# Reordered opening and last turns, and two FFN units run ahead of the last projection tile, in a streaming Conformer layer on eight cores

### What is the reference?

```python
def trunk_layer(x, kv_past, conv_past, ...):
    z = rmsnorm(x, g_mix) @ w_in
    q, k, v, u = jnp.split(z, [512, 1024, 1536], axis=-1)      # u has 1024 columns
    # frame t reads its own chunk of 64 and the 8 before it, with a clipped relative bias
    o_attn = band_attention(q, k, v, rel_table)
    # GLU -> causal depthwise convolution with 31 taps -> LayerNorm -> swish
    o_conv, new_conv = conformer_conv(u, conv_past, w_dw, b_dw, ln_g, ln_b)
    x = x + jnp.concatenate([o_attn, o_conv], axis=-1) @ w_out
    h = rmsnorm(x, g_ffn)
    x = x + (jax.nn.silu(h @ w_gate) * (h @ w_up)) @ w_down
    return x, new_k, new_v, new_conv
# outputs: rmsnorm(x, g_final), the new keys and values, the last 30 rows of the convolution's input
```

### Which lines change?

In the opening the constants are loaded in two parts (the gains first, the convolution's constants later), the first half of unit 0 is issued from ScalarE's queue, unit 3 is loaded and split earlier, and the norm roots are spread after the fourth unit where it was the third. The halo's splits move behind the first roots on both engines and are spread between the four gates; the fourth gate stands ahead of the negation of unit 10. In the turns the second LayerNorm mean goes from turn 13 to behind turn 14's transposes; the sample's value products go from turns 15 and 16 to turn 16 and behind it, and into another PSUM bank (bank 5); the table for SiLU is loaded in turn 15. After the turns the fourth head pair's value products precede the first parts of the output projection, whose order changes. At the FFN boundary the first two units run on k tiles 0 to 6, then on tile 7; VectorE's list is reordered, and the low halves of units 26, 28 and 30 move from GpSimd to VectorE. The FFN's column mean comes after the third unit. At the end VectorE makes six tiles of y in two operations of three tiles, stored by two transfers.

The diff, cut to its core:

```diff
 RUN_TAPS, TURN_TAPS = 3, 2
-LN_SUM, LN_MEAN, LN_VAR = 7, 9, 13
-SAMPLE_PV = {15: (0, 1), 16: (2, 3)}
+LN_SUM, LN_MEAN, LN_VAR = 7, 9, 14
+X_BANK = 5
 LOG_EXP, SIGMOID, SILU = "natural_log_exp_and_others", "sigmoid_and_others", "silu_and_others"
...
 EARLY_OUT = SLOTS
-X0 = OWN
+POOL_FROM = W_GU + 4
 CAST_FROM, CAST_TO = W_V + 2, W_OUT + SLOTS
...
 def lo_engine(u):
-    return "dma" if cast(u) else "dve" if u % 2 or u < CAST_FROM else "pool"
+    return "dma" if cast(u) else "dve" if u % 2 or u < POOL_FROM else "pool"
...
-        consts_in = sem("consts_in")
+        consts_in, gains_in = sem("consts_in"), sem("gains_in")
         bias_in = [sem(f"bias_in{i}") for i in range(2)]
...
-        Y_DVE = 6
+        Y_DVE, Y_STEP = 6, 3
...
-            sp.dma_start(cst[:, :], consts).then_inc(consts_in, 16)
             sp.dma_start(xu[:, 0:2, :], x_u[:, 0:2, :]).then_inc(xu_in[0], 16)
-            sp.dma_start(w_raw[:, 0, 0:D // 2], w_units[0, :, 0:D // 2]).then_inc(w0_landed, 16)
+            sp.dma_start(cst[:, 0:C_BDW], consts[:, 0:C_BDW]).then_inc(gains_in, 16)
             sp.dma_start(xu[:, 2:4, :], x_u[:, 2:4, :]).then_inc(xu_in[1], 16)
...
             sp.dma_start(xt_own[:, :, :], x_t[:, 3:6, :]).then_inc(xt_in[0], 16)
+            load(3)
             sp.dma_start(xt_s[0:DEC, :], x_t[0:DEC, 6, :]).then_inc(xt_in[1], 16)
+            sp.dma_start(cst[:, C_BDW:C_ALL], consts[:, C_BDW:C_ALL]).then_inc(consts_in, 16)
             sp.dma_start(xh[:, 0:2, :], x_h[:, 0:2, :]).then_inc(xh_in[0], 16)
-            load(3)
-            sp.dma_start(xh[:, 2:4, :], x_h[:, 2:4, :]).then_inc(xh_in[1], 16)
             load(4)
-            for i in range(2, 4):
+            for i in range(1, 4):
                 sp.dma_start(xh[:, 2 * i:2 * i + 2, :], x_h[:, 2 * i:2 * i + 2, :]).then_inc(xh_in[i], 16)
...
             loads(W_OUT + SLOTS, UNITS)
-            for i in range(Y_DVE // 2):
-                sp.wait_ge(y_dve, 2 * i + 2)
-                sp.dma_start(y_out[:, 2 * i:2 * i + 2, :], xu[:, 2 * i:2 * i + 2, PAST:PAST + W]).then_inc(sent, 16)
+            for i in range(Y_DVE // Y_STEP):
+                k0, k1 = Y_STEP * i, Y_STEP * (i + 1)
+                sp.wait_ge(y_dve, i + 1)
+                sp.dma_start(y_out[:, k0:k1, :], xu[:, k0:k1, PAST:PAST + W]).then_inc(sent, 16)
...
             sp.wait_ge(u_sent, 32)
-            sp.wait_ge(sent, 16 * 8)
+            sp.wait_ge(sent, 16 * 7)
...
                         range(KD), ready=split_ready if j == 0 else None).then_inc(unit_done, 1)
-                if j == 2:
+                if j == 3:
                     pe.wait_ge(rcol_ready, 2)
...
-                pe.wait_ge(out_lo, FT - 1)
-                out = o_psum[:, X0 + n * XROWS:X0 + (n + 1) * XROWS]
+                pe.wait_ge(run_evac, RUNS)
+                out = bank(X_BANK)[:, n * XROWS:(n + 1) * XROWS]
                 for j in range(4):
...
                     score(t + 1)
-                for n in SAMPLE_PV.get(t, ()):
-                    weigh_sample(n)
-                if t == LN_VAR:
-                    pe.wait_ge(run_evac, RUNS - 1)
-                    pe.wait_ge(ln_added, FT - 1)
-                    column_mean(bank(4)[:, 0:YW], ones_c, ssum[:, 0:YW]).then_inc(ln_var, 1)
                 if t and pv_pair(t - 1) is not None:
...
                     score_sample(0, FT // 2)
+                if t == NTURN - 1:
+                    weigh_sample(0)
+                    weigh_sample(1)
                 turn(t)
...
                     score_sample(FT // 2, FT)
-            out_part(0, 0, FT - 1)
-            out_part(2, 0, FT - 1)
+                if t == LN_VAR:
+                    pe.wait_ge(run_evac, RUNS - 1)
+                    pe.wait_ge(ln_added, FT - 1)
+                    column_mean(bank(4)[:, 0:YW], ones_c, ssum[:, 0:YW]).then_inc(ln_var, 1)
+            weigh_sample(2)
+            weigh_sample(3)
             weigh(FT - 1)
-            out_part(3, 0, FT - 1)
-            out_part(4, 0, FT - 1)
-            out_part(1, 0, FT - 1)
+            for j in (0, 1, 3, 4, 2):
+                out_part(j, 0, FT - 1)
             for j in range(EARLY_OUT):
...
-            for i in range(2 * FF):
+            def ffn_part(i, k0, k1):
+                n, out = W_GU + i, bank(BANKS[i])[:, 0:W]
+                if k0 == 0:
+                    pe.wait_ge(x1_done, i + 1)
+                    hi_wait(n)
+                for k in range(k0, k1):
+                    pe.wait_ge(fhi, k + 1)
+                    wh = w_hi[:, n % SLOTS, k * P:(k + 1) * P]
+                    pe.matmul(out, wh, f_hi[:, k, :], start=k == 0, stop=False)
+                    pe.wait_ge(flo, k + 1)
+                    pe.matmul(out, wh, f_lo[:, k, :], start=False, stop=False)
+                if k0 == 0:
+                    lo_wait(n)
+                for k in range(k0, k1):
+                    wl = w_lo[:, n % SLOTS, k * P:(k + 1) * P]
+                    last = pe.matmul(out, wl, f_hi[:, k, :], start=False, stop=k == KD - 1)
+                if k1 == KD:
+                    last.then_inc(unit_done, 1)
+            for i in range(2):
+                ffn_part(i, 0, KD - 1)
+            for i in range(2):
+                ffn_part(i, KD - 1, KD)
+            for i in range(2, 2 * FF):
                 f, up = divmod(i, 2)
...
                     pe.wait_ge(ffn_root, 1)
-                def f_ready(k):
-                    pe.wait_ge(fhi, k + 1)
-                    pe.wait_ge(flo, k + 1)
                 project(W_GU + i, bank(BANKS[i % 8])[:, 0:W], lambda k: f_hi[:, k, :], lambda k: f_lo[:, k, :],
-                        range(KD), ready=f_ready if i == 0 else None).then_inc(unit_done, 1)
-                if i == 0:
+                        range(KD)).then_inc(unit_done, 1)
+                if i == 2:
                     pe.wait_ge(sq1_added, KD)
...
+            act.dma_start(w_raw[:, 0, 0:D // 2], w_units[0, :, 0:D // 2]).then_inc(w0_landed, 16)
             act.preload_act_table_set(LOG_EXP)
-            act.wait_ge(consts_in, 16)
+            act.wait_ge(gains_in, 16)
             split_high(0, 0)
...
             highs(1, 3)
-            for t in range(3, VT):
+            for t in range(3, 6):
                 token_squares(t)
+            highs(3, 4)
+            token_squares(6)
             act.wait_ge(squared, 4)
             root(3, 6, P)
-            act.wait_ge(squared, 4)
             root(6, 7, DEC)
...
-            for k in range(0, 4):
-                split_high(k, 1)
-                if k in (0, 2):
-                    highs(3 + k // 2, 4 + k // 2)
             act.wait_ge(spread, 1)
             act.activation(rstd[:, 3 * P:NT], bank(7)[:, 0:NT - 3 * P], ACT.Copy).then_inc(rstd_ready, 1)
+            split_high(0, 1)
+            highs(4, 5)
+            split_high(1, 1)
             gate(0)
-            highs(5, 6)
-            for k in range(4, 7):
+            for k in range(2, 4):
                 split_high(k, 1)
-                if k == 5:
-                    highs(6, 7)
-            highs(7, 8)
+            highs(5, 6)
             gate(1)
+            highs(6, 7)
+            split_high(4, 1)
+            highs(7, 8)
+            split_high(5, 1)
+            gate(2)
             highs(8, 9)
+            split_high(6, 1)
             split_high(7, 1)
             highs(9, 10)
-            gate(2)
-            highs(10, 11)
             gate(3)
             act.preload_act_table_set(LOG_EXP)
-            highs(11, W_QK)
+            highs(10, W_QK)
             for t in range(3):
...
-                return o_psum[half(e), X0:X0 + FT * 40].rearrange(
+                return bank(X_BANK)[half(e), 0:FT * 40].rearrange(
                     "p (n c) -> p n c", c=40)[:, :, e * OWN_S:(e + 1) * OWN_S]
...
                     exponential(t + 1)
+                if t + 2 == NTURN:
+                    act.preload_act_table_set(SILU)
                 if t < SAMPLE_TURN - 2:
...
             last.then_inc(ox_hi, 1)
-            act.preload_act_table_set(SILU)
...
             swish(0)
+            swish(1)
             take_high(FT - 1)
...
             for k in range(FT):
-                if k + 1 < FT:
-                    swish(k + 1)
+                if k + 2 < FT:
+                    swish(k + 2)
                 conv_high(k)
...
-            dve.wait_ge(consts_in, 16)
+            dve.wait_ge(gains_in, 16)
             split_low(0, 0)
...
                 split_low(k, 0)
-            lows(1, 3)
-            for k in range(0, 4):
-                split_low(k, 1)
-                if k in (0, 2):
-                    lows(3 + k // 2, 4 + k // 2)
+            lows(1, 4)
             dve.wait_ge(rstd_ready, 1)
+            dve.wait_ge(consts_in, 16)
             scale_gate(0)
+            split_low(0, 1)
+            lows(4, 5)
             gated(0)
-            lows(5, 6)
-            for k in range(4, 7):
-                split_low(k, 1)
-                if k == 5:
-                    lows(6, 7)
```

(103 more changed lines are left out.)

### Where does the old version spend its time?

How to read it: one execution, slowest core, us unless ns; L and a number is a source line. 1 busy time by engine, 2 the same in 40 slices (tenths; PEclk the granted TensorE clock), 3 DMA queues, 4 the chain that set the end, 5 groups by cost and what they waited for, 6 DMA issues and landing times.

```text
span 438.5 us, 7123 instructions; the slowest of 8 cores (427.3 to 438.5 us)
## 1 busy us (share of the span) xinstructions
PE 397.8 (91%) x2865; PEld 374.4 (85%) x2865; DVE 245.5 (56%) x503; ACT 210.7 (48%) x349; POOL 113.6 (26%) x78
## 2 busy tenths in 40 slices
PE   5879999994999984798997999999999999999991
PEld 4869977794999982387996999999999999999991
DVE  1549589999687863330387344444444444463523
ACT  4496160525576573322465644555444555454431
POOL 1000021211120120000043444444444444444421
PEclk9979999998899999855997999999999999999997
DMA  7994969390987749210073565655556665666613
GB/s 206 323 316 139 305 112 224 71 262 20 235 201 189 217 108 307 82 28 1 15 273 97 152 188 190 191 179 174 181 191 193 186 169 182 220 203 192 197 46 98
DMA packets 22345, 75.23 MB, mean 172 GB/s; under 512 B 3396, under 2 KB 5060, under 8 KB 21800
## 3 DMA queue, kind: packets, MB, share of 16 engines
q1 hardware_dynamic: 17720, 58.77, 42.5%
q0 software_dynamic: 4320, 15.73, 16.2%
q10 hardware_dynamic: 272, 0.27, 0.2%
HBM read 72.56 MB, written 2.45 MB: 171 GB/s over the span
## 4 chain that ended last, share of the span: by engine, by line
PE 66%; DVE 16%; DMA 7%; ACT 5%; issue 3%; SPq 1%; DVEq 0%
DVE y L1088 11%; PE s_psum L482 8%; PE s_psum L483 8%; PE s_psum L487 8%; PE a_psum L482 6%; PE a_psum L483 6%; PE a_psum L487 6%; DMA xt_own<-x_t 3%; PE r_psum L487 3%; PE r_psum L482 3%; DMA w_hi<-w_units 3%; PE r_psum L483 3%; PE s_psum L615 3%; PE o_psum L629 2%; PE o_psum L483 2%
## 5 line engine op out<-in xcount | busy, mean ns | idle before, releaser
L429 POOL TENSOR_TENSOR w_lo<-w_raw,w_hi 128x1024 fp32r<-128x1024 f32 x35 | 88.1, 2516 | 148.8 <-ACT w_hi L771 148.8
L771 ACT ACTIVATE w_hi<-w_raw 128x1024 fp32r<-128x1024 f32 x80 | 84.2, 1053 | 26.4 <-DMA w_raw<-w_units 26.3
L1041 DVE TENSOR_TENSOR w_lo<-w_raw,w_hi 128x1024 fp32r<-128x1024 f32 x46 | 58.0, 1261 | 27.4 <-ACT w_hi L771 24.6
L1088 DVE SCALAR_TENSOR_TENSOR y<-u,cst,y 128x290 f32<-128x290 f32 x120 | 54.6, 512 | 1.0
L482 PE MATMUL s_psum<-f_hi,w_hi 128*128 128x260 f32 x168 | 41.0, 282 | 0.0
L483 PE MATMUL s_psum<-f_lo,w_hi 128*128 128x260 f32 x168 | 41.0, 282 | 0.0
L445 POOL DMA_DIRECT2D w_lo<-w_units x15 | 14.0, 936 | 92.5 <-ACT w_lo L776 92.5
L482 PEld LDWEIGHTS s_psum<-f_hi,w_hi 128*128 128x128 f32 x168 | 31.6, 188 | 0.0
L483 PEld LDWEIGHTS s_psum<-f_lo,w_hi 128*128 128x128 f32 x168 | 31.6, 188 | 0.0
L440 POOL DMA_DIRECT2D w_hi<-w_units x15 | 10.7, 713 | 67.1 <-PE a_psum L487 54.8
L1007 ACT ACTIVATE p_hi<-tmp 128x260 fp32r<-128x260 f32 x22 | 9.3, 422 | 32.8 <-DVE tmp L1316 32.8
(11 more groups left out here) (274 smaller groups left out, 1078.8 us busy)
## 6 DMA issues: line engine op xcount, KB each, us to landing
w_raw<-w_units SPq DMA_DIRECT2D x80, 512.0 KB, 3.6
w_hi<-w_units POOLq DMA_DIRECT2D x15, 512.0 KB, 7.6
w_lo<-w_units POOLq DMA_DIRECT2D x15, 512.0 KB, 8.0
comb<-band_bias SPq DMA_DIRECT2D x8, 640.0 KB, 8.3
xh<-x_h SPq DMA_DIRECT2D x4, 482.0 KB, 17.5
xt_own<-x_t SPq DMA_DIRECT2D x1, 1536.0 KB, 14.5
xt_halo<-x_t SPq DMA_DIRECT2D x1, 1536.0 KB, 11.0
xu<-x_u SPq DMA_DIRECT2D x4, 318.0 KB, 6.9
```

What stands on the lines that cost most here:

```text
L429: pool.tensor_tensor(w_lo[:, n % SLOTS, :], w_raw[:, n % SLOTS, :], w_hi[:, n % SLOTS, :].bitcast(F32), ALU.subtract).then_inc(lo_done["po ...
L771: act.activation(w_hi[:, n % SLOTS, :], w_raw[:, n % SLOTS, :], ACT.Copy).then_inc(hi_done, 1)
L1041: dve.tensor_tensor(w_lo[:, n % SLOTS, :], w_raw[:, n % SLOTS, :], w_hi[:, n % SLOTS, :].bitcast(F32), ALU.subtract).then_inc(lo_done["dve ...
L1088: dve.scalar_tensor_tensor(out=y[:, c, :], in0=u[:, c, t:t + YW], scalar=w, in1=y[:, c, :], op0=ALU.mult, op1=ALU.add).then_inc(tap_done, 1)
```

### How fast was the old version?

| | before |
|---|---|
| time, median of 3 runs | 439.93 us (439.81 to 440.47) |
| profiled execution, own time | 440.26 us |
| span of its slowest core (core 2) | 438.5 us |
| spans of the 8 cores | 427.3 to 438.5 us |
| TensorE busy | 397.8 us, 91% |
| VectorE busy | 245.5 us, 56% |
| ScalarE busy | 210.7 us, 48% |
| GpSimd busy | 113.6 us, 26% |

### What was predicted before the run?

The prediction took TensorE to wait on short chains of the other engines where the change touches; gains of 4.5 + 2 + 4 - 1 + 0.7 = 10.2 us gave 429.7 us, range 425.5 to 434.5.

### Did it help?

Change in run time: -3.1%.

| | before | after |
|---|---|---|
| time, median | 440.2 us (4 runs) | 426.74 us (4 runs, 424.77 to 427.9) |
| ratio | | 0.9692, 95% interval 0.9646 to 0.9739 |
| profiled execution, own time | 440.26 us | 427.9 us |
| spans of the 8 cores | 427.3 to 438.5, mean 434.2 us | 417.0 to 426.1, mean 421.6 us |
| TensorE busy, slowest core | 397.8 us | 392.0 us |

What follows compares the result with a forecast made beforehand.

Steps and rivals of the forecast that it cites:

- Opening, forecast 4.5 us: Before the first score: fourth gate ahead of the negation takes most of VectorE's 5.7 us standstill away, counted as 4.5 us.
- Last turns, forecast 2 us: Around the sample turn: TensorE's 2.6 us squared-sum wait leaves the path, turn 15 loses filling sample products; 2 us gained.
- FFN boundary, forecast 4 - 1 = 3 us: At the FFN boundary: 3.1 us f_lo wait and about 1 us low clock go, 4 us; less 1 us for unit 4.
- The forecast wait of the fifth unit: In the FFN: an earlier unit 4 may wait about 1 us for its weight high half.
- End, forecast 0.7 us: At the kernel's end: two wide multiplications replace six that took 3.11 us, saving 0.7 us.
- The feared other side: Opening and FFN: VectorE overloaded, first score unmoved, FFN units wait for weight halves; about 442 us, slower 0.04.

### Why was the prediction right, and which of its terms missed?

The change was forecast at 429.7 us (range 425.5 to 434.5) and measured at 426.74 us against 440.2 us. The direction and the range held. The forecast gain of 10.2 us was about 3 us too small: its terms for the last turns and for the FFN boundary were too small. On the mean of the cores, where the gain was 12.6 us, they missed by 1.15 and 1.6 us, the opening's term was 1.4 us too large, and 1.0 us more came between the first score and the sample's scores and at the end. That these errors cancel in part is luck.

**Main cause.** TensorE's chain was broken at three places by short waits for other engines, mostly VectorE, and it ran at half clock around them. The change shortens both. On the mean of the 8 cores TensorE's idle time fell from 38.9 to 31.2 us, 1.3 us of it at the end, and the time in which it was busy at half clock from 40.5 to 30.0 us. The first is worth 7.7 us, and the second half of its 10.5 us, 5.3 us: together 13.0 us, where the mean span fell by 12.6 us (434.2 to 421.6). (The granted clock over the span, 0.937 before and 0.953 after, gives 55 and 40 us at half clock, but this counts idle time too.) Three pieces put into the kernel before one at a time gave almost the same as they do together: the opening (first score 106.5 to 103.9 us, together 103.5), the last turns (41.8 to 38.3 us, together 38.65), the FFN boundary (144.7 to 140.2 us on the six cores compared, together 140.2 on all).

**Opening, forecast 4.5 us: right in mechanism, too large on the mean.** The step said that VectorE's taps start late because ScalarE reaches the fourth gate behind a negation that waits for a transfer. With nothing but the gate put ahead of that negation, the first score came at 103.0 us where it had been at 106.5 us (means; 105.2 to 107.1 in all kernels with the old order), the whole gain of the opening. The other pieces of the new opening added nothing to it that shows: with all of them it came at 103.9 us. The mean gain of the whole change was 3.1 us, that of the latest first score of any core 5.0 us (109.9 to 104.9). By core the gain follows VectorE's wait in the main, 7.2 us on core 2, where it was 5.7 us, and 1.2 us on core 0, where it was 1.8 us; core 5 is the exception, with 0.3 us for 2.65 us. The step read the other cores' waits too narrowly: they were 1.8 to 4.4 us where it said 1.8 to 3.9, and the wait for the keys was 4.1 to 5.7 us where it said 4.8 to 5.4.

**Last turns, forecast 2 us: the first term that missed.** Measured 3.15 us in the change and 3.5 us alone. The step said that the 2.6 us wait for the squared sum leaves the path, that a wait for the softmax takes some of it back; it counted nothing for the 1.4 us wait for the sample's low half. With only that mean moved, the stretch fell by 1.1 us (1.6 us against another kernel on the same chip), since a wait of 3.1 us for the softmax's probabilities came in its place. With the whole turn change the 1.4 us wait went too, and all idle time together fell by 1.8 us. And the step left the clock out. TensorE was busy at half clock for 21.2 us of this 41.8 us stretch; with the whole turn change it was 17.7 us. Half of the difference, 1.7 us, is the other half of the gain. The waits that a row of the wait view names are only the visible part: the matmuls between them ran at half speed. The same 24 matmuls (the last head pair's value products) took 2.38 us at full clock and 4.54 us at half (core 0 before, core 4 after):

```profile
197.81 2.38 PE L629 MATMUL o_psum<-pT,v 128*64 128x256 f32 x24
```

```profile
188.10 4.54 PE L628 MATMUL o_psum<-pT,v 128*64 128x256 f32 x24
```

The Trainium skill, "TensorE: Matmul & The Clock Gate", Part 1, says that the clock's gate passes half of the pulses when TensorE has been less busy; the trace agrees as to the half, with 2.38 and 4.54 us.

**FFN boundary, forecast 4 - 1 = 3 us: the second term that missed.** The step said that TensorE's 3.1 us wait for the low half of the FFN's input (f_lo) goes, with 1 us of low clock behind it, because VectorE no longer makes f_lo beside a GpSimd subtraction and two units fill the rest, and that 1 us for a weight half of the FFN's fifth unit comes. Measured 4.6 us, and the causes were right. A low half of f took 2.40 us beside GpSimd's subtraction (core 2):

```profile
234.08 2.35 POOL L429 TENSOR_TENSOR w_lo<-w_raw,w_hi 128x1024 fp32r<-128x1024 f32 x1 [2.86 <-ACT w_hi L771]
```

With only the three low halves given to VectorE all f_lo took 0.48 us, TensorE's wait fell from 3.1 to 3.7 us (by core) to 1.0 to 1.4 us, and the kernel from 457.84 us by 3.0 us (ratio 0.9935). No time at half clock was left behind the wait, where another kernel on the same chip, with the old low halves, had 3.4 us on six of its eight cores. The Trainium skill, "SBUF — State Buffer", section "SBUF: two separate sides", says that VectorE with two SBUF inputs and a GpSimd instruction that reads SBUF exclude each other for a whole instruction; the trace agrees, since that f_lo, started at 234.32 us, ended at 236.72 us, 0.3 us behind GpSimd's at 236.43 us. The clock behind the wait was worth about 2.1 us (4.3 us of busy time at half clock before, none after) where the step took 1. The forecast wait of the fifth unit came, at 0.8 us.

**End, forecast 0.7 us: missed.** The step said that two multiplications of three tiles each in place of six narrow ones save 0.7 us. VectorE's part did fall from 3.11 to 2.30 us, as forecast. But GpSimd's two tiles, which run beside it, went from 1.76 to 2.84 us and became the last to end, the same on all eight cores. The kernel after (core 5):

```profile
417.97 2.30 DVE L1354 TENSOR_TENSOR xu<-xu,rstd 128x780 f32<-128x780 f32 x2 [2.12 <-ACT rstd L1044]
418.01 2.84 POOL L457 TENSOR_TENSOR xu<-xu,rstd 128x260 f32<-128x260 f32 x2 [9.24 <-ACT rstd L1044]
418.97 1.72 SPq L405 DMA_DIRECT2D y_out<-xu  x2
420.89 0.41 ACTq L1046 DMA_DIRECT2D y_out<-xu  x1
```

and before (core 2):

```profile
430.94 1.76 POOL L458 TENSOR_TENSOR xu<-xu,rstd 128x260 f32<-128x260 f32 x2 [10.11 <-ACT rstd L1022]
432.14 2.26 SPq L406 DMA_DIRECT2D y_out<-xu  x3
432.74 0.42 ACTq L1024 DMA_DIRECT2D y_out<-xu  x1
```

The last store is issued 3.33 us after VectorE's start where it was 3.51 us (421.30 - 417.97, and 434.40 - 430.89): 0.2 us. The stretch behind the last addition fell from 11.85 to 10.5 us on the mean of the cores, but kernels with the old end show 10.2 to 11.6 us there, so of the 1.3 us no more than these 0.2 us can be put down to the new one.

**The feared other side.** An overloaded VectorE was the way to a slower kernel. VectorE's chain did stay the last to end before the first score (TensorE waits 1.7 us for it on core 5, 4.1 us on core 3), but it ended earlier than before, and the three low halves added 3.7 us of work to it where the eight f_lo had taken 9.4 us or more and now take 3.8 us.

### What carries over to other kernels?

When an engine's list holds a wait for a transfer, look at what stands behind it: one gate put ahead of such a wait gave all of the opening's gain. When waits sit in a stretch at half clock, add to their own length half of the busy time at half clock that they cause; half of all time at half clock is too much, since it counts the waits again. A wait that ends at the same softmax chain as its neighbour is only in part removed by moving it (1.1 to 1.6 of 2.6 us), and a faster VectorE operation beside GpSimd can hand the last place to GpSimd.

### What did the runs show of the hardware that was not expected?

On the chip on which the kernel with only the LayerNorm mean moved and the kernel with only the three low halves moved ran, the FFN ran below full clock on all eight cores although TensorE was never idle (core 0, kernel with the LayerNorm mean moved; busy time of TensorE, its weight loads, VectorE, ScalarE and GpSimd, granted clock, DMA share, GB/s):

```profile
280.00:290.00 10.00, 10.00 (x77) 10.00 (x76) 4.50 (x8) 4.45 (x8) 5.08 (x2) 0.81 0.50 159
```

The granted clock is 0.81, neither of the two levels (1.2 and 2.4 GHz) seen elsewhere; in the kernel before on its first chip the same stretch stood at 1.00, and the unchanged kernel took 457.84 us here against 440.2 us. The Trainium skill, "TensorE: Matmul & The Clock Gate", Part 1, names a peak-current limit of 13/16 of the clock for a die of which three cores run dense matmuls; this chip agrees with it (0.81), the first one does not (1.00 on all eight cores). Times of different chips can therefore differ by 4% for one kernel, while the stretch ahead of the first score was nearly the same (106.5 us, and 106.8 and 107.1 us for two kernels that leave it as it was).
